# Loading the input projection's weights in single precision with a cast on chip, and six PSUM banks in turn before the first scores

## The diff under test

w_in now comes on the hardware queue (issued by SyncE) in single precision, in eight pieces between the slabs, into buffers that lie where later tiles lie, and is cast to bf16 by ScalarE (pieces 0, 2, 4, 6) and VectorE (1, 7, 3, 5). Each projection matmul waits for its own piece. GpSimd's memsets wait for the casts whose buffers they overwrite. VectorE fills `silz` before `srep`. Until the first use of iteration 6, six banks are taken in turn, four of them from the PSUM of scores and values; chunk 3 comes ahead of the query transposes in iterations 0 to 5. In the diff, changes of a `src` line from `fb[...]` to `banks6[...]` alone are left out.

```diff
--- before.py
+++ after.py
@@ -70,6 +70,11 @@
...
         return self.tensors[b]
+    def settle(self, engine, which):
+        for b in which:
+            engine.wait_ge(self.left[b][0], self.left[b][1])
...
@@ -189,9 +194,11 @@
...
             uses += [("chunk", x, 2)]
+        if it < LAG:
+            uses += [("chunk", x, 3)]
         if 2 <= x - 1 < NX:
             uses += [("queries", x - 1)]
-        if x < NX:
+        if LAG <= x < NX:
             uses += [("chunk", x, 3)]
...
@@ -210,7 +217,8 @@
...
     uses += [("xn2T", t) for t in range(3, NT)]
-    return {u: i % 2 for i, u in enumerate(uses)}
+    early = uses.index(("chunk", LAG, 0))
+    return {u: i % 6 if i < early else i % 2 for i, u in enumerate(uses)}
...
@@ -297,6 +305,14 @@
...
     ebias = sb("scores", "ebias", [128, 5, 1024], BF16)
+    again("xpath")
+    region["xpath"][1] += 20480
+    wf = [sb("vals", "wf0", [128, INC]), sb("keys", "wf1", [128, INC]), sb("keys", "wf2", [128, INC]), sb("wout", "wf3", [128, INC]),
+          sb("xpath", "wf4", [128, INC]), sb("xpath", "wf5", [128, INC]),
+          nc.alloc_sbuf_tensor_at("t_wf6", [128, INC], F32, offset=region["scores"][0] + RP * 2048)]
+    wf.append(wf[0])
+    again("vals", "keys", "wout")
     qd = sb("keys", "qd", [128, RQ, 8, 2, 128], BF16)
...
@@ -346,10 +362,15 @@
...
+        banks6 = [fb[0][:], fb[1][:], pu[0], pu[1], pd[0], pd[1]]
         d_cT, d_id, d_cols, d_gA, d_gB, d_sink, d_g1, d_g2 = (sem("d_cT"), sem("d_id"), sem("d_cols"), sem("d_gA"), sem("d_gB"),
...
         d_stage = [sem("d_stage%d" % i) for i in range(3)]
-        d_win, d_maskA = sem("d_win"), sem("d_maskA")
+        d_wf = [sem("d_wf%d" % i) for i in range(8)]
+        s_cast = [sem("s_cast%d" % i) for i in range(8)]
+        d_maskA = sem("d_maskA")
         d_bias = [sem("d_bias%d" % i) for i in range(5)]
...
@@ -381,7 +402,7 @@
...
         NB = NT // 4
-        bf = lambda bank: bank[:].bitcast(BF16)
+        bf = lambda bank: bank.bitcast(BF16)
         v26 = lambda ap: ap.rearrange("p (h d) -> p h d", d=HD)
...
@@ -443,8 +464,14 @@
...
+            def load_win(i):
+                if i == 7:
+                    sp.wait_ge(s_cast[0], 1)
+                e.dma_start(out=wf[i][:], in_=win_d[i * 128:(i + 1) * 128, :]).then_inc(d_wf[i], 16)
             e.dma_start(out=cTs[:], in_=cT_d).then_inc(d_cT, 16)
             load_slab(0)
+            load_win(0)
             load_slab(1)
...
@@ -454,10 +481,13 @@
...
             e.dma_start(out=esink[:], in_=sink_d.partition_broadcast(128)).then_inc(d_sink, 16)
+            load_win(1)
+            load_win(7)
             load_rope(0)
...
                 load_slab(q)
+                load_win(q - 1)
             load_x(2)
...
@@ -516,11 +546,14 @@
...
             pool = Once(e)
-            for k in range(8):
-                e.dma_start(out=w_in[:, k, :], in_=win_d[k * 128:(k + 1) * 128, :]).then_inc(d_win, 16)
             e.dma_start(out=maskA[:], in_=maskA_d).then_inc(d_maskA, 16)
+            pool.wait_ge(s_cast[0], 1)
+            pool.wait_ge(s_cast[1], 1)
+            pool.wait_ge(s_cast[7], 1)
             e.memset(vcaug[:], 1.0).then_inc(s_vone, 1)
             e.memset(vaug[:], 1.0).then_inc(s_vone, 1)
+            pool.wait_ge(s_cast[2], 1)
             e.memset(qd[:], 0.0).then_inc(s_qz, 1)
...
@@ -529,6 +562,7 @@
...
                         pool.wait_ge(s_col, 1)
+                        pool.wait_ge(s_cast[6], 1)
                     elif j < VERSIONS[v - 1][1]:
...
@@ -599,7 +633,7 @@
...
             pe = Once(e)
-            banks = Banks(fb, TURN)
+            banks = Banks(banks6, TURN)
...
@@ -647,8 +681,8 @@
...
                 pe.wait_ge(s_eT, 2 * (x // 2) + 2)
-                pe.wait_ge(d_win, 128)
                 for k in range(8):
+                    pe.wait_ge(s_cast[k], 1)
                     mm = e.matmul(bank[:, 0:width], xnT[(x // 2) % 2][:, k, (x % 2) * 128:(x % 2 + 1) * 128],
...
@@ -715,10 +749,13 @@
...
                     yield from idle(5)
+                if it < LAG:
+                    yield from chunk(x, 3)
                 if 2 <= xq < NX:
...
                 yield
-                yield from chunk(x, 3) if x < NX else idle(2)
+                if it >= LAG:
+                    yield from chunk(x, 3) if x < NX else idle(2)
                 if 0 <= xq < NX:
...
@@ -792,15 +829,17 @@
...
                 n = it - LAG
+                if n == 0:
+                    banks.settle(pe, (2, 3, 4, 5))
                 if 0 <= n < NT:
                     total = len(SLOTS[n])
-                    fill = Pace(between(it), pieces(it), total)
+                    filler = Pace(between(it), pieces(it), total)
                     for s in range(total):
...
                             values(G)
-                        fill.step()
-                    fill.rest()
+                        filler.step()
+                    filler.rest()
                 else:
...
@@ -1000,14 +1039,22 @@
...
             e.activation(esink[:], esink[:], AF.Exp).then_inc(s_esink, 1)
+            def cast(i):
+                act.wait_ge(d_wf[i], 16)
+                e.copy(w_in[:, i, :], wf[i][:]).then_inc(s_cast[i], 1)
+            cast(0)
             x_square(0)
             roots1(1, 0, 1)
+            cast(2)
             act.wait_ge(s_slab, 4)
...
             roots1(2, 0, 1)
+            cast(4)
             act.wait_ge(s_slab, 8)
             e.copy(rowb[:, 1024:2048], pss[1][:]).then_inc(s_row, 1)
+            cast(6)
             for it in range(LAST):
...
@@ -1200,6 +1247,7 @@
...
                 dve.wait_ge(s_g1, 1)
+                dve.wait_ge(s_cast[3], 1)
                 for i in range(2):
...
@@ -1282,17 +1330,25 @@
...
             e.memset(silz[:], 0.0).then_inc(s_silz, 1)
-            e.tensor_copy(srep[:], sil[:, :, 0:1].to_broadcast([128, 8, 128])).then_inc(s_srep, 1)
             dve.wait_ge(s_silz, 1)
             e.tensor_copy(silz[:, :, 0:2], sil[:]).then_inc(s_silz, 1)
+            e.tensor_copy(srep[:], sil[:, :, 0:1].to_broadcast([128, 8, 128])).then_inc(s_srep, 1)
             dve.wait_ge(d_gA, 16)
...
             e.tensor_copy(idb[:], idf[:]).then_inc(s_idb, 1)
+            def cast(i):
+                dve.wait_ge(d_wf[i], 16)
+                e.tensor_copy(w_in[:, i, :], wf[i][:]).then_inc(s_cast[i], 1)
             x_norm(0)
+            cast(1)
+            cast(7)
             x_norm(1)
+            cast(3)
+            cast(5)
             dve.wait_ge(s_col, 1)
...
             pairs = po[:, 0:32].rearrange("p (k w) -> p k w", w=2)
```

More of the change, by code:

```diff
@@ L881, in take_chunk @@
             def take_chunk(x, c):
-                src = fb[TURN["chunk", x, c]]
+                src = banks6[TURN["chunk", x, c]]
                 act.wait_ge(s_C, c_count(x, c))
@@ L1045, in take_xnT @@
             def take_xnT(p, h):
-                src = fb[TURN["xnT", p, h]]
+                src = banks6[TURN["xnT", p, h]]
                 w = 1 if p == 0 else 0
@@ L1093, in take_queries @@
             def take_queries(x):
-                i, src = x - 2, fb[TURN["queries", x]]
+                i, src = x - 2, banks6[TURN["queries", x]]
                 dve.wait_ge(s_QX, i + 1)
@@ L1104, in take_keys @@
             def take_keys(x):
-                i, src = x - 2, fb[TURN["keys", x]]
+                i, src = x - 2, banks6[TURN["keys", x]]
                 dve.wait_ge(s_QY, x + 1)
@@ L1165, in take_mT @@
             def take_mT(m):
-                src = fb[TURN["mT", m]]
+                src = banks6[TURN["mT", m]]
                 dve.wait_ge(s_mTp, m + 1)
@@ L1171, in residual @@
             def residual(m, h):
-                src, cs = fb[TURN["out", m, h]], slice(h * 512, (h + 1) * 512)
+                src, cs = banks6[TURN["out", m, h]], slice(h * 512, (h + 1) * 512)
                 dve.wait_ge(s_OP, 2 * m + h + 1)
@@ L1177, in take_late @@
             def take_late(q):
-                src = fb[TURN["slab", q]]
+                src = banks6[TURN["slab", q]]
                 dve.wait_ge(s_slab, slab_count(q))
@@ L1189, in late_columns @@
             def late_columns():
-                src = fb[TURN["columns",]]
+                src = banks6[TURN["columns",]]
                 dve.wait_ge(s_col, 2)
@@ L1214, in take_xn2T @@
             def take_xn2T(t):
-                blk, src = t // 4, fb[TURN["xn2T", t]]
+                blk, src = t // 4, banks6[TURN["xn2T", t]]
                 dve.wait_ge(s_tr2, t + 1)
```

## What the kernel has to compute

```python
mod = (jax.nn.silu(c) @ w_mod[l] + b_mod[l])[:, None, :]
sh1, sc1, g1, sh2, sc2, g2 = jnp.split(mod, N_MOD, axis=-1)
h = _modulate(_rms_norm(x, norm1_g[l]), sh1, sc1)
q_a, k_a, v_a, q_b, k_b, v_b = _in_proj(h, w_in[l])      # h @ w_in, SEQ 4096, D 1024
q_a = _axial_rope(_rms_norm(q_a, qn_a[l]), row_pos, col_pos)
...
o_a = _window_gqa_latent(q_a, k_a, v_a, k_ac, v_ac, sink_a[l])
o_b = _neighbourhood_latent(q_b, k_b, v_b, k_bc, v_bc, rpb_b[l])
x_new = x + g1 * _merge(o_a, o_b, on_a[l], on_b[l], w_out[l])
h2 = _modulate(_rms_norm(x_new, norm2_g[l]), sh2, sc2)
x_new = x_new + g2 * _swiglu(h2, w_gate[l], w_up[l], w_down[l])
```

## Where the time went without the edit

| what | before |
|---|---|
| device time, median of 3 (lowest to highest) | 2013.53 us (2012.48 to 2229.64) |
| the profiled execution, its time / its slowest core's span | 2015.16 us / 2013.1 us |
| spans of the 8 cores | 2002.1 to 2013.1 us |
| busy over the span: PE, DVE, ACT, POOL | 87%, 47%, 38%, 4% |
| granted TensorE clock, mean of the slowest core | 0.971 |
| first matmul of a slab starts (VectorE's copy to `srep`, 13.29 us, stands before it) | 19.35 us |
| first exponential of scores in the chain that ended last | 201.40 us |
| 150 to 200 us: PE, DVE, ACT busy | 33.70, 35.87, 24.21 us |
| 300 to 700 us: PE, DVE, ACT busy of 400 us | 339.84, 261.17, 273.11 us |
| DMA share in 0:25, 25:50, 50:75, 75:100 us | 0.92, 1.00, 0.62, 0.70 |
| DMA rate in the same stretches | 194, 192, 188, 220 GB/s |
| one ScalarE copy of 128x1024 f32 (`rowb`) | 1.01 us |

### Its profile

One profiled execution on the slowest core, in us unless ns is written; L12 is line 12 of the kernel. 1 busy time (PEld: TensorE's weight loads), 2 busy tenths in 40 slices (PEclk: granted clock), 3 DMA queues, 4 the chain that ended last, 5 costly groups with the idle time before them and its releaser, 6 DMA issues.

```text
span 2013.1 us, 32638 instructions; the slowest of 8 cores (2002.1 to 2013.1 us)
## 1 busy us (share of the span) xinstructions
PE 1757.1 (87%) x11644; PEld 946.9 (47%) x11846; DVE 943.4 (47%) x1699; ACT 774.3 (38%) x1336; POOL 70.8 (4%) x89
## 2 busy tenths in 40 slices
PE   3776788888888888888766999999999999999999
PEld 1333455555555555555433444444444444444444
DVE  2157666665667777777543323333332333333212
ACT  0134766666667777777661101011010101011010
POOL 3010100000000000000110000000000000000000
PEclk8698999999999999999987999999999999999999
DMA  9651523122233311111989120110303011120201
GB/s 194 203 147 49 133 98 108 65 102 94 76 77 90 85 67 67 67 46 37 162 153 212 26 105 22 63 63 15 104 8 115 11 74 53 42 84 1 84 1 63
DMA packets 70685, 164.30 MB, mean 82 GB/s; under 512 B 5504, under 2 KB 34816, under 8 KB 70528
## 3 DMA queue, kind: packets, MB, share of 16 engines
q1 hardware_dynamic: 50816, 134.60, 19.6%
q0 software_dynamic: 19712, 27.59, 9.1%
HBM read 156.21 MB, written 33.55 MB: 94 GB/s over the span
## 4 chain that ended last, share of the span: by engine, by line
PE 63%; ACT 11%; DVE 10%; issue 10%; DMA 4%; SPq 1%; DVEq 0%; ACTq 0%; POOLq 0%
PE p_pss L826 15%; PE p_pss L831 15%; PE p_po L843 15%; ACT t_P L1020 4%; PE p_fb L652 4%; PE p_fb L687 4%; PE p_po L782 2%; PE p_fb L621 2%; DMA t_stage<-w_mod 2%; DVE t_xnT L1055 2%; PE p_pss L762 2%; ACT t_raw L908 1%; PE p_pss L610 1%; DVE t_ms L1082 1%; DVE t_o_sb L1142 1%
## 5 line engine op out<-in xcount | busy, mean ns | idle before, releaser
L1020 ACT ACTIVATE t_P<-p_pss 128x1024 bf16<-128x1024 f32 x378 | 383.4, 1027 | 151.1 <-PE p_pss L762 88.9
L1034 ACT ACTIVATE t_sg<-p_pss 128x512 f32<-128x512 f32 x176 | 105.1, 597 | 777.0 <-PE p_pss L826 777.0
L652 PE MATMUL p_fb<-t_w_in_bf,t_xnT 128*128 128x512 bf16 (+1 forms) x1246 | 290.5, 365 | 81.5 <-ACT t_raw L908 50.2
L826 PE MATMUL p_pss<-t_xn2T,t_wg 128*128 128x512 bf16 x1376 | 330.8, 380 | 4.2 <-DVE t_xn2T L1223 2.5
L831 PE MATMUL p_pss<-t_xn2T,t_wu 128*128 128x512 bf16 x1380 | 330.0, 379 | 1.5
L1342 DVE TENSOR_TENSOR t_actT<-p_pss,t_sg 128x512 bf16<-128x512 f32 x176 | 121.8, 692 | 420.6 <-PE p_pss L831 415.0
L843 PE MATMUL p_po<-t_wd,t_actT 128*128 128x512 bf16 x1380 | 303.7, 379 | 1.5
L831 PEld LDWEIGHTS p_pss<-t_xn2T,t_wu 128*128 128x128 bf16 x1408 | 137.8, 98 | 166.2 <-issue 0.2
L843 PEld LDWEIGHTS p_po<-t_wd,t_actT 128*128 128x128 bf16 x1408 | 137.7, 98 | 166.1
L826 PEld LDWEIGHTS p_pss<-t_xn2T,t_wg 128*128 128x128 bf16 x1408 | 136.8, 98 | 163.0 <-issue 4.4
L652 PEld LDWEIGHTS p_fb<-t_w_in_bf,t_xnT 128*128 128x128 bf16 x1328 | 121.2, 99 | 187.4 <-issue 99.1
(11 more groups left out here) (111 smaller groups left out, 1653.1 us busy)
## 6 DMA issues: line engine op xcount, KB each, us to landing
t_stage<-w_mod SPq DMA_DIRECT2D x24, 1024.0 KB, 8.3
t_xt<-x SPq DMA_DIRECT2D x32, 512.0 KB, 4.6
t_xres<-x SPq DMA_DIRECT2D x32, 512.0 KB, 3.7
xs_scratch<-t_xres SPq DMA_DIRECT2D x32, 512.0 KB, 2.6
t_xin<-xs_scratch SPq DMA_DIRECT2D x32, 512.0 KB, 4.4
t_xrs<-xs_scratch SPq DMA_DIRECT2D x32, 512.0 KB, 3.6
out<-t_xrs SPq DMA_DIRECT2D x32, 512.0 KB, 2.6
t_ebias<-biasB POOLq DMA_DIRECT2D x21, 256.0 KB, 6.8
```

What stands on the lines that cost most here:

```text
L652: mm = e.matmul(bank[:, 0:width], xnT[(x // 2) % 2][:, k, (x % 2) * 128:(x % 2 + 1) * 128], w_in[:, k, c0:c0 + width], start=(k == 0), sto ...
L826: mm = e.matmul(pg[J % 2], wg[g][:, k, jj * 128:(jj + 1) * 128], xn2T[blk % 2][:, k, :], start=(k == 0), stop=(k == 7))
L1020: e.activation(P[:, G % RP, :], pss[G % 2][:], AF.Exp).then_inc(s_P, 1)
L1034: e.activation(sg[:], pg[J % 2], AF.Silu).then_inc(s_sg, 1)
```

## Measured

Change in run time: -0.49%.

The changed kernel takes 2003.52 us against 2013.53 us: a ratio of 0.9951 (95% interval 0.9934 to 0.9968), about 10 us. Timed once more it took 2004.14 us, a ratio of 0.9932 (0.9916 to 0.9948) to the kernel before as timed beside it, some 13 us. So it is faster, but by about half of the 23.5 us that were forecast. Ratios leave out the executions in which the cores of one die ran at a lower granted clock, while the medians of times hold them, which moves none by more than 0.7 us; of the kernel with pieces 2 to 6 of w_in behind slab 7 only the one execution without such cores is given, and the four cores at full clock in two others spanned 1984.7 to 1994.1 us, against 1986.3 to 1993.1 us in that one.

A forecast was written before the change was run, and what follows sets the result against it. The prediction took the DMA engines to bound the opening. It summed 10 us from an earlier slab 7 and 13 us from shorter iterations to 23 us, 2013.5 to 1990 us, range 1977 to 2004 us.

The forecast's parts named there:

- an earlier start of the projection: In the opening: slab 7 lands near 67 us instead of 77.6 us, 10 us earlier, before the first projection matmul.
- The DMA work hardly changes: In the opening: w_in in single precision takes 32 us on the hardware queue, against about 28 us on the casting queue.
- The queue no longer runs dry, but for a gap of 3 us behind the first cast: In the opening: 61 us of full work up to slab 7, plus 3 us of start and 3 us for a gap.
- The point that the gain was counted from: Opening before the change: slab 7 lands at 77.6 us, first projection matmul starts at 94.5 us; 10 us gained from there.
- What the order of the bytes costs: Up to slab 7: about 17.9 MB (eight slabs, seven pieces of w_in, the context), 61 us of full work.
- The banks, 13 us: From 94 to 200 us: six banks remove most of TensorE's 17.4 us wait; period 17.5 to 14 us, four iterations.
- The rival: an in-order queue at 192 GB/s brings slab 7 at 93 us: In the opening: 17.9 MB land 16 us later; with only 6 us won by the banks, 2023 us.
- What is won before the first scores is carried to the end: After the first 200 us: nothing is touched and TensorE is 85% busy up to 700 us, so the gain stays.

## Afterwards

### Why the prediction was right or wrong

The forecast was 1990 us (1977 to 2004 us): 10 us from an earlier start of the projection and 13 us from shorter iterations. The direction was right, the time of 2003.52 us lies just inside the range, and the sum was about twice too large. **The term that failed is the first: that w_in on the hardware queue brings slab 7, and with it the first projection matmul, 10 us earlier.** With w_in's new loading alone the kernel took 2014.41 us, a ratio of 0.9995 (0.9982 to 1.0008) to before: about 1 us, with zero inside the interval, instead of 10. **The main cause of the measured gain is the six banks.** With them put in besides, and nothing else changed, that kernel took 2002.74 us, 11.7 us less; the kernel before with the banks and the new place of chunk 3 took 2002.19 us, a ratio of 0.9925 (0.9905 to 0.9944).

Point by point (instants are medians of the eight cores unless said otherwise):

- *The DMA work hardly changes.* Right: 75.4% of 16 engines' time in the first 130 us before, 76.4% after. The Trainium skill, "DMA: Bandwidth & Descriptors", section "Issuing engines are not separate DMA queues", says that transfers from every issuing engine run on the same 16 DMA engines and interleave; the trace of the kernel before agrees, as from 25 to 50 us the two queues' shares, 64.9% and 35.0%, add up to the whole.
- *The queue no longer runs dry, but for a gap of 3 us behind the first cast.* Wrong. SyncE issues its loads in order, so its wait for the cast of piece 0 of w_in held back slab 3 and all after it until 30.75 us on the slowest core; that cast stood behind a 4 KB load that landed at 25.7 us. The DMA share was 0.03 from 28 to 32 us. With the cast put ahead of that load, slab 7 landed at 67.6 us instead of 73.0, the first projection matmul started at 84.6 us instead of 87.7, and the time was 1999.05 us.
- *The point that the gain was counted from.* The other large part of the miss. The forecast put the first projection matmul 10 us ahead of 94.5 us, the row of the slowest core, which was also the latest of the eight; the median core's started at 89.4 us. With that cast moved ahead slab 7 landed at 67.6 us and that matmul started at 84.6 us, just where the forecast had them (67 and 84.5 us), and yet that was only 4.8 us earlier than before. So of the 10 us some 5.1 came from comparing the latest core before with a typical one after, 3.1 went into that wait, and 1.7 were there at the first projection matmul, within the spread of the opening.
- *What the order of the bytes costs.* The forecast counted seven pieces of w_in ahead of slab 7 and took this for harmless as long as the engines stay busy. But only the slabs lead to the shift and scale columns. With the cast ahead of the 4 KB load and, besides, pieces 2 to 6 behind slab 7, the matmuls for the columns started 13.2 us earlier than with the cast alone moved, the first projection matmul 7.6 us earlier, and the time was 1994.91 us in one execution. Before, w_in ran beside the slabs on a queue of its own, and neither stood behind the other.
- *The banks, 13 us: the period, the time from one iteration to the next, would go from 17.5 us to 14, in four iterations.* Right in mechanism; that the size was near was in part luck. TensorE's 17.4 us of waits for ScalarE's copies fell to 1.0 us, and its remaining waits are for VectorE's xnT, as was argued from VectorE's load. But the two periods that the 17.5 us were read from became 15.5 us each and not 14 (35.8 us for both, then 31.1), the one before them shrank by more than forecast (19.3 to 14.6 us), and the fourth grew from 21.1 to 22.4 us. The four together gave 7.8 us, and some 2 us more came between the first projection matmul and the first of these periods.
- *The rival: an in-order queue at 192 GB/s brings slab 7 at 93 us.* It did not come. The rate of 192 GB/s, from 25 to 50 us, was that of a stretch in which the casting queue took most of the engines' time (the two lines below this list, of the kernel before, 25 to 50 us: packets, MB, share of 16 engines). With single-precision transfers the engines of the changed kernel moved 322 GB/s from 50 to 75 us. The rival's idea was half right, though: the in-order queue is what took part of the gain away, by a wait in it and by what stood ahead of slab 7, and not by its rate.
- *What is won before the first scores is carried to the end.* Right: VectorE's scaling of queries and keys of the fifth full iteration, close to the first scores, began 11.3 us earlier than before; the slowest core's span was 11.4 us shorter, the median core's some 10.

```profile
q0 software_dynamic: 807, 2.76, 64.9%
q1 hardware_dynamic: 1339, 2.03, 35.0%
```

Still open: the size of the gain with pieces 2 to 6 of w_in behind slab 7, since it rests on one execution; and why of 5.4 us at slab 7, won by moving the cast, only 3.1 us reach the first projection matmul, of which the lower clock of slab 7's eight matmuls (5.5 us in the median against 3.7) is one shown part.

### What to carry to other kernels

A wait placed in a queue that issues in order holds back every load behind it: ask of each such wait what it stands on, down to the smallest transfer, and put the instruction that releases it ahead of anything unrelated on its engine. Where DMA binds the opening, equal bytes are not equal time: order the loads by what the chain of waits needs next, and price a change by which transfer lands when. A load that waits for a buffer is such a wait too: with pieces 2 to 6 of w_in behind slab 7 the weights stood behind it while the DMA engines were idle (share 0.02 from 44 to 48 us on the slowest core). On eight cores read such landing times from all of them, and split a change of two parts into its parts before believing a sum.

### What the runs showed of the hardware that was not expected

VectorE slows by far beside GpSimd's memsets. The copy to `srep` took 13.29 us before, beside memsets of 1.29, 4.04 and 7.01 us on GpSimd that ended at 18.46 us, and 0.69 us in the changed kernel with none beside it. In the changed kernel it is the normalising of a tile that is hit (timeline of VectorE and, in the second fence, of GpSimd):

```profile
52.31 4.83 DVE L1090 TENSOR_SCALAR t_xn_bf<-t_xt,t_rs 128x1024 bf16<-128x1024 f32 x1 [13.44 <-ACT t_rs L906]
```

```profile
49.67 6.93 POOL L557 MEMSET t_qd<- 128x8192 bf16 x1 [5.59 <-ACT t_w_in_bf L1044]
```

The same instruction took 0.75 us at 31.03 us. It ended at 57.14 us, 0.5 us after the memset. The Trainium skill, "SBUF — State Buffer", section "SBUF: two separate sides", says that VectorE (in its two-port modes) and GpSimd share a port pair that one of them holds for a whole instruction while the other is blocked; the trace agrees in that both VectorE instructions end just after the last memset (0.6 and 0.5 us). It does not show which of the two held the ports: the copy to `srep` had begun 0.7 us before the first memset. In the kernel with pieces 2 to 6 of w_in behind slab 7 the same befell a cast of a piece of w_in, 6.9 to 7.9 us on six cores beside a memset of 6.93 us and 1.36 us on the other two. Neither the copy nor the normalising lay on the chain of the slowest core: TensorE's start on slab 0 came 7.6 us earlier after, and slab 3 was still issued no sooner (30.75 against 29.05 us).

The other surprise is the spread of the opening: in one execution of the kernel before, the column matmuls started between 74.0 and 84.5 us on the eight cores, and the core with the latest start was the slowest at the end (2013.1 us, against 2002.1 us for a core that started them at 75.1 us).
